# Two-layer diffusion backbone on eight cores: the order around the mixer's second half, its third convolution and the weight loads

## What was changed

1. TensorE computes output projection block (0, 0) ahead of the last attention item's weighted sum. The first eight blocks go to four PSUM banks that held scores in place of two, and wait only for the 14 divided blocks that they read.
2. ScalarE does `qk_rs(5)` ahead of `exp_a(4)` and `exp_a(5)`, and `exp_a(6)` and `exp_a(7)` after the second exponential of the second half. VectorE does `qk(5)` ahead of `a_a(4)` to `a_a(7)`, and squares item 5 itself (`qk_sq(5)` was on GpSimd).
3. The third column's convolution, ten instructions on GpSimd, becomes eight on VectorE (`conv_late(2, ...)`), spread among the scans and divisions of the first half's end.
4. Feed-forwards 1 to 3 issue the down weights from the second ring load on, one at a time, in place of pairs from the fourth on. In feed-forward 1 the six modulation slabs in the ring come every 5 steps from step 10, in place of steps 6, 10, 16, 22, 28, 34.

```diff
-          1: {6: (0, 16), 10: (0, 17), 16: (1, 2), 22: (1, 3), 28: (1, 0), 34: (1, 1)},
+          1: {10: (0, 16), 15: (0, 17), 20: (1, 2), 25: (1, 3), 30: (1, 0), 35: (1, 1)},
...
+OUT_PS = [o % 4 if o < 8 else 4 + o % 2 for o in range(32)]
...
+        def out_block(l, t, d):
+            o = l * 16 + t * 8 + d
...
+            if l == 0 and d == 0:
+                q.wait_ge(s_aob, 14 + 2 * t)
+                q.wait_ge(s_yb, 4)
+            if l == 0 and t == 0:
+                if d >= 4:
+                    q.wait_ge(s_ox, d - 3)
+            else:
+                q.wait_ge(s_ox, o - 1)
+            w = slab(("out", l, d // 4))
+            for k in range(8):
+                ins = e.matmul(PS[OUT_PS[o]], w[:, k, (d % 4) * 128:(d % 4) * 128 + 128], mixed_rows(l, k, t),
+                               start=k == 0, stop=k == 7)
+            ins.then_inc(s_om, 1)
...
@@ TensorE, attention @@
                 if n + 2 < n1:
                     scores(n + 2)
+                if n == NI - 1:
+                    out_block(0, 0, 0)
                 weighted(n)
@@ TensorE, mixer0 @@
             attention(J_END[1], J_END[3])
-            q.wait_ge(s_aob, 16)
-            q.wait_ge(s_yb, 4)
             out_proj(0)
@@ ScalarE, attention @@
+                if n == J_END[1] + 1:
+                    exp_a(6)
+                    exp_a(7)
@@ ScalarE, mixer0 @@
+            qk_rs(5)
             exp_a(4)
             exp_a(5)
-            qk_rs(5)
-            exp_a(6)
-            exp_a(7)
             attention(J_END[1], J_END[3])
@@ VectorE, mixer0 @@
             divided(2)
             xb_f32(2)
+            conv_late(2, 0)
+            divided(3)
+            conv_late(2, 1)
             scan(2)
-            divided(3)
+            divided(4)
             scan(3)
-            divided(4)
             xb_f32(3)
+            conv_late(2, 2)
+            divided(5)
             mixed(1)
-            divided(5)
-            conv_last(0)
-            conv_last(1)
+            conv_late(2, 3)
             qk_f32(4)
             qk_sq(4)
+            conv_late(3, 0)
             divided(6)
-            conv_last(2)
+            conv_late(3, 1)
+            conv_late(3, 2)
             divided(7)
-            conv_last(3)
+            conv_late(3, 3)
...
             qk_f32(5)
+            qk_sq(5)
             i_xc(6)
             ada(*ADA_MIX[1])
             i_xc(7)
             ada(*ADA_MIX[2])
+            qk(5)
             for jd in range(4, 8):
                 a_a(jd)
-            qk(5)
@@ GpSimd @@
-                if fi > 0 and use[0] == "f" and 3 <= use[2] < 9:
-                    for i in range(2 * (use[2] - 3), min(NG, 2 * (use[2] - 3) + 2)):
+                if fi > 0 and use[0] == "f" and 1 <= use[2] < 10:
+                    for i in ((0,), (1,), (2,), (3,), (4,), (5,), (6,), (7, 8), (9, 10))[use[2] - 1]:
                         load_down(fi, i)
...
-        conv(2)
...
-        qk_sq(5)
```

More of the change, by code:

```diff
@@ L87 @@
 GELU_N = (2, 4, 5, 6)
-CONV0, CONV1 = (0, 7, 14), (7, 14, 25)
+CONV1 = (7, 14)
+OUT_PS = [o % 4 if o < 8 else 4 + o % 2 for o in range(32)]
 V_PS = (4, 5, 4, 5, 0, 1, 0, 1)
@@ L334, in build @@
                                             [sem("nk_out0"), sem("nk_out1")])
-    s_c0, s_xf, s_cv, s_cl, s_gl, s_sig, s_xa, s_sqt = sem("conv_tap"), sem("xb_f32"), sem("conv"), sem("conv_last"), sem("gelu"), sem("sigm"), sem("exp_a"), sem("sqrt")
+    s_c0, s_xf, s_cv, s_c2, s_cl, s_gl, s_sig, s_xa, s_sqt = sem("conv_tap"), sem("xb_f32"), sem("conv"), sem("conv_third"), sem("conv_last"), sem("gelu"), sem("sigm"), sem("exp_a"), sem("sqrt")
     s_ui, s_aa, s_us, s_mk, s_sc, s_st, s_hs, s_yb = (sem("i_xc"), sem("a_a"), sem("u_s"), sem("a_cut"), sem("scan"),
@@ L461, in ffn @@
                             ss_added(nb)
+        def out_block(l, t, d):
+            o = l * 16 + t * 8 + d
+            filled(("out", l, d // 4))
+            if l == 1 and d == 0:
+                q.wait_ge(s_fcd, 8 + 8 * (t + 1))
+                q.wait_ge(s_fmid, 4 * (t + 1))
+                q.wait_ge(s_xup, 48)
+            if l == 0 and d == 0:
[11 more added lines that the diff above has]
+            ins.then_inc(s_om, 1)
         def out_proj(l):
@@ L466, in out_proj @@
                 for d in range(8):
[L467 to L478, removed]
+                    if l == 1 or t == 1 or d > 0:
+                        out_block(l, t, d)
                     if d > 1:
@@ L554, in gates @@
                 q.wait_ge(s_cl, 8)
+            elif j == 2:
+                q.wait_ge(s_c2, 8)
             else:
@@ L1178, in out_proj @@
                     q.wait_ge(s_om, l * 16 + t * 8 + d + 1)
-                    stt(X[:, t, d, :], PS[4 + d % 2], gate_of(l, 1, d), X[:, t, d, :], ALU.mult, ALU.add).then_inc(s_ox, 1)
+                    stt(X[:, t, d, :], PS[OUT_PS[l * 16 + t * 8 + d]], gate_of(l, 1, d), X[:, t, d, :], ALU.mult, ALU.add).then_inc(s_ox, 1)
                     if l == 0 and t == 1 and d == 2:
@@ L1213, in conv, with conv_late @@
                 e.tensor_copy(out=XCB[j], in_=xc).then_inc(s_cv, 1)
-        def conv_last(step):
-            xf, xc = T2[1], XC[1]
+        def conv_late(j, step):
+            xf, xc, s = T2[j - 2], XC[j - 2], (s_c2, s_cl)[j - 2]
             xs, cs = xf.rearrange("p (s t) -> p s t", s=4), xc.rearrange("p (s t) -> p s t", s=4)
             if step == 0:
-                q.wait_ge(s_xf, 2)
-                q.wait_ge(s_ui, 4)
-                ts(xc, xf, par("conv_w", 7), par("conv_b", 3), ALU.mult, ALU.add).then_inc(s_cl, 1)
+                q.wait_ge(s_xf, j - 1)
+                q.wait_ge(s_ui, 2 * (j - 1))
+                ts(xc, xf, par("conv_w", 4 + j), par("conv_b", j), ALU.mult, ALU.add).then_inc(s, 1)
@@ L1223, in conv_last @@
             if step == 1:
-                q.wait_ge(s_cl, 1)
-                stt(cs[:, :, 1:256], xs[:, :, 0:255], par("conv_w", 3), cs[:, :, 1:256], ALU.mult, ALU.add).then_inc(s_cl, 1)
-                stt(cs[:, 1:4, 0:1], xs[:, 0:3, 255:256], wm(0, 3), cs[:, 1:4, 0:1], ALU.mult, ALU.add).then_inc(s_cl, 1)
+                q.wait_ge(s, 1)
+                stt(cs[:, :, 1:256], xs[:, :, 0:255], par("conv_w", j), cs[:, :, 1:256], ALU.mult, ALU.add).then_inc(s, 1)
+                stt(cs[:, 1:4, 0:1], xs[:, 0:3, 255:256], wm(0, j), cs[:, 1:4, 0:1], ALU.mult, ALU.add).then_inc(s, 1)
@@ L1227, in conv_last @@
             if step == 2:
-                q.wait_ge(s_cl, 3)
-                stt(cs[:, :, 0:255], xs[:, :, 1:256], par("conv_w", 11), cs[:, :, 0:255], ALU.mult, ALU.add).then_inc(s_cl, 1)
-                stt(cs[:, 0:3, 255:256], xs[:, 1:4, 0:1], wm(2, 3), cs[:, 0:3, 255:256], ALU.mult, ALU.add).then_inc(s_cl, 1)
+                q.wait_ge(s, 3)
+                stt(cs[:, :, 0:255], xs[:, :, 1:256], par("conv_w", 8 + j), cs[:, :, 0:255], ALU.mult, ALU.add).then_inc(s, 1)
+                stt(cs[:, 0:3, 255:256], xs[:, 1:4, 0:1], wm(2, j), cs[:, 0:3, 255:256], ALU.mult, ALU.add).then_inc(s, 1)
@@ L1231, in conv_last @@
             if step == 3:
[L1232 to L1237, removed]
+                q.wait_ge(s, 5)
+                stt(cs[:, :, 0:254], xs[:, :, 2:256], par("conv_w", 12 + j), cs[:, :, 0:254], ALU.mult, ALU.add).then_inc(s, 1)
@@ L1239, in xb_f32 @@
+                stt(cs[:, 0:3, 254:256], xs[:, 1:4, 0:2], wm(3, j), cs[:, 0:3, 254:256], ALU.mult, ALU.add).then_inc(s, 1)
+                q.wait_ge(s, 7)
+                q.wait_ge(s_bdm, 4 * (j - 1))
+                e.tensor_copy(out=XCB[j - 2], in_=xc).then_inc(s, 1)
         def xb_f32(j):
@@ L1260, in a_a @@
                 if jd == 4:
-                    q.wait_ge(s_cv, CONV1[2])
+                    q.wait_ge(s_c2, 8)
                 else:
@@ L1523, in qk_sq @@
             e.tensor_tensor(out=SQq, in0=QF[u % 2], in1=QF[u % 2], op=ALU.mult).then_inc(s_qsq, 1)
[L1525 to L1549, removed]
         for use in MIX_LOADS[:4]:
```

## What the kernel has to compute

```python
for l in range(2):
    x += 0.5 * gate1 * swiglu(mod(rms_norm(x)), ffn1[l])
    hh = mod(rms_norm(x))
    if l == 0:                                  # mix_ab
        q, k, v, xb, gb = split(hh @ w_in)
        q = rms_norm(q) * q_g / 8;  k = rms_norm(k) * k_g
        o = attention(q, k, v)                  # 8 heads of 64: 4 pairs of heads, 4 blocks of 256 queries
        xc = conv_b + sum(xb shifted by (-1, 0, 1, 2) * conv_w)      # 512 channels: 4 columns of 128
        # in both directions: r, i = sigmoid(block_diag(xc)); a = exp(c * r * log_sigmoid(lam))
        #                     u = sqrt(1 - a*a) * (i * xc);   h = scan(h = a*h + u)
        y = concat(o, (h_f + h_b) * gelu(gb)) @ w_out
    else:
        y = real(fft2(hh)) @ w_out_c
    x += gate2 * y
    x += 0.5 * gate3 * swiglu(mod(rms_norm(x)), ffn2[l])
# mod(h) = h * (1 + scale) + shift; scale, shift and gate are silu(cond) @ w_ada[l] + b_ada[l]
```

## Baseline

| what | value |
|---|---|
| time, median of 3 runs | 1323.44 us (1322.81 to 1324.34) |
| the profiled execution: its own time | 1321.78 us |
| its span on the slowest core (core 5) | 1320.0 us |
| spans of the eight cores | 1313.2 to 1320.0 us |
| TensorE busy | 1212.8 us (92%) |
| VectorE, ScalarE, GpSimd busy | 558.2, 422.9, 120.5 us |
| VectorE busy in 350 to 370, 370 to 390, 390 to 410 us | 15.42, 18.22, 13.75 us of 20 |
| TensorE busy in 370 to 390 us, in 410 to 430 us | 20.00, 8.13 us of 20 |
| granted clock in 410 to 430, in 490 to 510 us | 0.75, 0.83 |
| DMA share in 530 to 550, 560 to 680 us | 0.36, 0.93 to 1.04 but for the last 10 us (0.74) |

### Its profile

The page is one execution under the profiler, slowest core; times in us unless marked ns, Lnnn a source line. Parts: engine busy times, 40 slices in busy tenths (PEclk is TensorE's granted clock), DMA queues, the critical chain, the costliest instruction groups (busy, mean ns, idle before and its releaser), DMA issues.

```text
span 1320.0 us, 17499 instructions; the slowest of 8 cores (1313.2 to 1320.0 us)
## 1 busy us (share of the span) xinstructions
PE 1212.8 (92%) x6414; PEld 562.2 (43%) x6414; DVE 558.2 (42%) x839; ACT 422.9 (32%) x602; POOL 120.5 (9%) x171
## 2 busy tenths in 40 slices
PE   1599999999795879998999999999998999999999
PEld 1244444444352344443444444444444444444444
DVE  1133412345887554454435443445544253432111
ACT  3351111237777673511111341111133254111100
POOL 1001000012262000011000001100000000110000
PEclk9999999999898788999999999999998999999999
DMA  9969966314426185499983108999415414994011
GB/s 181 199 108 160 173 115 115 74 17 100 108 41 107 38 135 97 81 156 173 172 156 65 32 1 133 171 172 160 83 32 153 71 32 79 165 172 80 17 56 56
DMA packets 27938, 139.75 MB, mean 106 GB/s; under 512 B 5072, under 2 KB 5328, under 8 KB 15952
## 3 DMA queue, kind: packets, MB, share of 16 engines
q0 software_dynamic: 22096, 121.12, 54.7%
q1 hardware_dynamic: 5760, 17.52, 3.9%
HBM read 251.33 MB, written 8.40 MB: 197 GB/s over the span
## 4 chain that ended last, share of the span: by engine, by line
PE 78%; DMA 11%; ACT 5%; DVE 3%; issue 3%; POOL 0%; DVEq 0%; ACTq 0%; POOLq 0%
PE pp L378 40%; PE pp L452 23%; DMA RING<-wgu 7%; DMA RING<-wada 4%; PE pp L476 4%; PE pp L731 2%; PE pp L619 2%; ACT SCR L794 1%; PE pp L602 1%; PE pp L605 1%; PE pp L493 1%; PE pp L539 1%; ACT HID L794 1%; ACT WD L794 1%; PE pp L518 1%
## 5 line engine op out<-in xcount | busy, mean ns | idle before, releaser
L378 PE MATMUL pp<-H,RING 128*128 128x512 bf16 x2880 | 632.1, 381 | 22.0 <-DMA RING<-wgu 14.4
L378 PEld LDWEIGHTS pp<-H,RING 128*128 128x128 bf16 x2880 | 280.8, 98 | 364.1 <-issue 34.6
L794 ACT ACTIVATE SCR<-pp 128x512 f32<-128x512 f32 (+2 forms) x230 | 154.8, 674 | 520.8 <-PE pp L378 470.2
L452 PE MATMUL pp<-HID,WD 128*128 128x512 bf16 x1408 | 306.3, 379 | 0.0
L1030 DVE TENSOR_TENSOR HID<-SCR,pp 128x512 bf16<-128x512 f32 x176 | 121.0, 688 | 352.6 <-PE pp L378 345.9
L452 PEld LDWEIGHTS pp<-HID,WD 128*128 128x128 bf16 x1408 | 137.1, 98 | 164.2
L1033 DVE SCALAR_TENSOR_TENSOR X<-pp,COEF,X 128x512 f32<-128x512 f32 x96 | 72.1, 751 | 222.2 <-PE pp L452 191.8
L794 ACT ACTIVATE SCR<-X 128x512 bf16<-128x512 f32 (+1 forms) x96 | 59.0, 627 | 226.4 <-DVE X L1033 193.6
L1033 DVE SCALAR_TENSOR_TENSOR SCR<-RING,SCF,SCR 128x512 f32<-128x512 bf16 x133 | 99.6, 749 | 8.3
L794 ACT ACTIVATE H<-SCR,MOD,COEF 128x512 bf16<-128x512 f32 x96 | 71.9, 808 | 20.4 <-DVE MOD L1030 14.1
L1030 DVE TENSOR_TENSOR SCR<-X,SCR 128x512 f32<-128x512 f32 x96 | 62.4, 687 | 20.3 <-ACT SCR L794 19.0
(11 more groups left out here) (108 smaller groups left out, 657.1 us busy)
## 6 DMA issues: line engine op xcount, KB each, us to landing
RING<-wgu POOLq DMA_DIRECT2D x44, 1024.0 KB, 19.6
RING<-wada POOLq DMA_DIRECT2D x36, 1024.0 KB, 13.2
WD<-wdn POOLq DMA_DIRECT2D x44, 512.0 KB, 22.7
RING<-win POOLq DMA_DIRECT2D x5, 1024.0 KB, 8.8
X<-xin SPq DMA_DIRECT2D x2, 2048.0 KB, 16.2
RING<-wout POOLq DMA_DIRECT2D x4, 1024.0 KB, 10.8
yout<-X SPq DMA_DIRECT2D x16, 256.0 KB, 2.0
RING<-btab POOLq DMA_DIRECT2D x4, 896.0 KB, 8.5
```

Of the source, the lines that this page charges most:

```text
L378: ins = e.matmul(out, wv[:, k, cols], H[:, k, tk(t)], start=k == 0, stop=k == 7)
L452: ins = e.matmul(PS[4 + g % 2], WD[:, f, d * 128:(d + 1) * 128], HID[:, f, tk(t)], start=f == 0, stop=f == NF - 1)
L794: return e.activation(out=out, in_=in_, func=func, **kw)
```

## A guess before measuring

TensorE was taken to set the end, by its idle time and the clock lost by it. Restart 3, attention's end 5.5 and feed-forward 1 5 make 13.5 us off, rounded down by 1: 1311 us, range 1305.5 to 1318.

## On the chip

Run time went down by 0.79%.

The changed kernel takes 1312.99 us (median of 5 runs, 1310.18 to 1314.33) against 1323.44 us before: 10.4 us less, ratio 0.9921 with a 95% interval of 0.991 to 0.9932. In the profiled execution (1312.21 us) the slowest core is core 4 with a span of 1310.4 us; the eight spans run from 1301.7 to 1310.4 us. The mean span falls from 1316.8 to 1306.7 us. The ratios further down leave out single executions that took 5 to 13% longer at a lower granted clock on one die or both, while the times given beside them are medians of all executions.

What follows compares the result with a forecast made beforehand.

Steps and rivals of the forecast that it cites:

- The attention's end: End of the attention: output blocks fill idle 1.71 and 2.75 us, first projection matmuls run faster; 5.5 us off.
- the half clock behind them: Output projection: its first eight matmuls no longer take about twice their time after the idleness, about 2 us.
- The loss on the first squares: After the attention's end: a wait for the first squares takes back about half a microsecond.
- The restart: Restart of the attention after 9.81 us idle: about 5 us sooner, 2 us taken back at the third item, 3 us stay.
- Feed-forward 1: TensorE's 9.1 us of waits for gate and up weights: two down loads move into earlier DMA slack, 5 us back.
- The convolution: Third convolution on VectorE: about 6.5 us more work, some 4 us repaid without GpSimd beside it, rest in slack; counted nothing.
- strongest way to the other side: Late VectorE stretches the first half's end by 6.5 us, down loads cost another 10 us: 1327 us; chance of slower 0.05.
- The second half of that way: Feed-forwards 1 and 2: down loads queue ahead of the ring's and cost another 10 us.
- waits that only move: Whole kernel: the sum of 13.5 us off is rounded down by 1 for waits that move instead of vanishing.

## Review

### Why the prediction was right in sum, and where two of its terms were not

The forecast was 1311 us with a range of 1305.5 to 1318; 1312.99 us was measured. The main cause of the 10.4 us is that TensorE no longer idles for things that can come earlier or need not be waited for, at three places: 6.2 us at the attention's end, 2.1 us net at its restart, 3.3 us in feed-forward 1 (means over the cores in the profiled executions). In the third the two halves of the load change work against each other: with only the modulation slabs' steps put back, the kernel took 0.9851 of the time before. With only the change to the output projection the kernel gained 6.7 us, with only the change around the attention's restart 3.2 us; with the load order alone undone the changed kernel took 0.9943 of the time before instead of 0.9921.

**The attention's end: right, a little small.** The forecast was 5.5 us: two idle times of 1.71 and 2.75 us, about 2 us for the half clock behind them, less half a microsecond. These terms add up to 6.0, not 5.5, and 6.2 us came. The loss on the first squares was put at half a microsecond and is 0.58. With the first output block moved back behind the attention's last weighted sum, the stretch still gains 5.2 us. So what carries it is that the first blocks wait only for the divisions that they read and have four banks, and the early block adds 1.0.

**The restart: right in kind, too large.** The forecast said that the norm ahead of the exponentials brings the restart 5 us sooner, and that two exponentials moved behind the second item take 2 us back. Counted from TensorE's last longer wait in the gates (1.98 us), on cores whose clock took the same course it came 3.3 us sooner (18.95 to 15.65 us; 3.8 us in the mean) and 1.2 to 1.7 us were taken back. Two things were missed. The first is in the timeline of ScalarE, core 5 before:

```profile
417.10 1.28 ACT L794 ACT_TABLE_LOAD   x1
418.39 2.19 ACT L794 ACTIVATE WD<-WD,SM 128x1024 f32<-128x1024 f32 x2
420.49 1.10 ACT L794 ACTIVATE SCR<-pp,SM 128x1024 f32<-128x1024 f32 x1
421.68 1.06 ACT L794 ACTIVATE SCR<-SCR 128x1024 f32<-128x1024 f32 x1
```

and core 4 after:

```profile
421.91 1.28 ACT L810 ACT_TABLE_LOAD   x1 [2.87 <-PE pp L560]
423.20 1.11 ACT L810 ACTIVATE SCR<-pp,SM 128x1024 f32<-128x1024 f32 x1
424.41 1.06 ACT L810 ACTIVATE SCR<-SCR 128x1024 f32<-128x1024 f32 x1
```

Before, the load of the table that the exponentials and the norm use went ahead of the two exponentials, at 417.10 us, when TensorE had not yet summed the squares (418.70 us). Now the norm is the first that needs it, and the 1.28 us stand between the sum and the norm. The norm begins 2.02 us after the sum's start instead of 1.79: moving it ahead of the exponentials gained nothing on ScalarE. What gained is VectorE's order, the last step on core 5 before and on core 4 after:

```profile
426.92 0.75 DVE L1033 SCALAR_TENSOR_TENSOR HID<-SCR,SM 128x512 bf16<-128x512 f32 x1
```

```profile
425.57 0.75 DVE L1050 SCALAR_TENSOR_TENSOR HID<-SCR,SM 128x512 bf16<-128x512 f32 x1 [3.83 <-ACT SCR L810]
```

Before, ScalarE had ended the norm at 422.74 us and VectorE took it up 4.2 us later, behind squares of the recurrence; now it takes it up at once. The second thing missed is the square on VectorE: it delays the modulation vector that TensorE's next product waits for (that wait grew from 1.15 to 2.56 us), so the sum of squares itself comes half a microsecond later, counted from the gates (9.06 us after them instead of 8.54). In all, 0.52 us are lost up to the sum and 0.23 from there to the norm, and 4.06 are gained from the norm to the restart (8.62 to 4.56 us), which makes 3.3 us. No kernel was run with only ScalarE's or only VectorE's order changed.

**Feed-forward 1: the term that failed.** TensorE waited 9.1 us for gate and up weights there on the slowest core, 7.8 us in the mean of the eight. The forecast counted the change of the loads (down weights issued earlier and one at a time, modulation slabs at later steps) as one thing, "two down loads move into that slack and others behind", 5 us back of 9.1. What was measured was 3.3 us, and it is the difference of two large effects. With only the down loads spread and the slabs at their old steps, the stretch has no wait for weights on any core, 152.2 us in place of 163.6, and the kernel takes 0.9851 of the time before, against 0.9921 for the change as a whole. The later slab steps give 7.0 us back. The slabs are weights of the modulation that lie in the same ring of four slots and are read by VectorE over four steps. Read later, they hold their slots longer, and the ring's next load waits just when the DMA engines have time: in 560 to 570 us their share is 0.39 with the later steps and 1.01 with the old ones, and the eighth gate and up load is issued at 608.68 instead of 597.89 us. Over the 111 us up to the issue of the tenth load the DMA engines move 133 instead of 145 GB/s. That load is issued at the same time in both kernels, but with the later steps less of what was issued ahead of it is done: TensorE waits 4.57 us for it on the slowest core and then runs at a granted clock of 0.71 from 650 to 660 us. The prediction looked at the amount of data per stretch and not at which load waits for which slot, nor at the clock behind the waits: against the kernel without waits the stretch before was 10.4 us longer, with 7.8 us of waits. That the stretch needs nearly all of DMA's rate is true, but it was no reason to leave 4 us of waits: the engines are as busy (1.00 to 1.04 from 560 to 610 us) in the kernel without waits. Two down loads did move into the slack, as forecast; whether the rest of their 11.4 us comes from these two or from issuing the others one at a time was not measured.

The Trainium skill, "HBM Reference", section "Specifications (TRN2)", gives about 358 GB/s per core when both cores of a pair stream. The profile of the kernel before shows 171 to 172 GB/s moved from 590 to 620 us, at a DMA share of 1.00 to 1.03; the weights are float32 at the source and bfloat16 where they land, so twice that, 344 GB/s, is an estimate of what is read. It is close to the page's figure, but no run here shows the read rate of such a stretch.

**The convolution: right.** The forecast counted nothing: 6.5 us of new work on VectorE, 4 us of it paid by instructions that no longer run beside GpSimd. The new instructions take 6.0 us. Against the kernel before, a square fell from 2.46 to 1.22 us, a `tensor_scalar` from 1.89 to 0.81, a product from 1.88 to 1.23; with three more (1.94 to 1.28, 0.93 to 0.17 and 2.61 to 2.35) that is 4.6 us. With the convolution put back on GpSimd the ratio was 0.9922 against 0.9921. The forecast's strongest way to the other side, a late VectorE that stretches the first half by 6.5 us, did not come: that half took 57.8 us against 57.5. The Trainium skill, "SBUF — State Buffer", section "Who interferes with whom", has it that a VectorE instruction with two inputs in SBUF contends with a GpSimd instruction that reads SBUF; the 2.46 and 1.22 us agree. The same section says that copies and `tensor_scalar` can contend too; 1.89 and 0.81 us agree.

The second half of that way, down loads that queue ahead of the ring's and cost feed-forwards 1 and 2 another 10 us, did not come either: the former is shorter, and from feed-forward 1's down matmuls to the next mixer it is 309.5 us before and after.

Together: of the forecast's 13.5 us, 0.9 are missing at the restart and 1.7 in feed-forward 1, and 0.7 more came at the attention's end, which makes 11.6, as the stretches give. The forecast took 1 us off for waits that only move; in the profiled execution 1.5 us go to a later start and first half. The mean start of the first half lay anywhere from 350 to 354 us in kernels whose code up to there is the same, so no cause in the change is shown for it. That the sum came within 2 us is luck in part: feed-forward 1's 3.3 us are what two large effects of opposite sign left over, and the misses of the other terms cancel.

### What to carry to other kernels

When loads go round a ring of slots, the time at which a slot is given up decides when the DMA engines can work. Here it paid to spread the loads that need no slot (11.4 us), and it cost 7.0 us to move the loads whose consumer reads a slot over several steps to later steps. A change in the order of loads is best measured in its parts. The load that a wait names need not be the one that was issued late: what counts is also how much of the loads issued ahead of it is still to be moved. When a ScalarE function is moved ahead of others, the table load can move with it: here 1.28 us that used to be hidden then stood on the path.

### What the runs showed of the hardware

A wait does not always cost clock: behind a 1.71 us wait of TensorE alone six matmuls of 512 columns took 1.46 us, behind 1.71 and then 2.75 us, with one short group of matmuls (0.60 us) between, the first six took 2.72 us. Eight cores with the same program and the same waits also did not agree on it. In the gates between the attention's halves, behind waits of 0.46 and 1.98 us, some cores keep the full clock and others run groups of matmuls at half; from the second of these waits to the attention's restart that makes 18.95 or 20.6 us before, and 15.65 or 17.8 us after. A stage's mean over few cores can move by 1 us for that reason alone.

A saturated DMA stage need not cost TensorE anything. With the down loads spread and the slabs at their old steps, a DMA share of 1.00 to 1.04 stood in the stretches from 560 to 610 us and from 650 to 670 us of feed-forward 1, and TensorE was busy there for 10.00 us of every 10.
